# The mLSTM stage of a decoder step, rebuilt as a pipeline over its tiles

## What was changed

- Tile order is 4, 0, 1, 2, 3. Log weights alternate between PSUM banks 0 and 7, key-query products between 1-2 and 5-6; `DT`, `STb` and `Cp` have two buffers. TensorE makes log weights and key-query products of the next tile ahead of the sums of this one.
- GpSimd scales the keys, makes the masked sample queries `qmask` and values `vm` (now two of each, in `n_buf`) and scales the sample states; VectorE did all of these.
- The copies of keys and values are shared: ScalarE tiles 0, 2, 4, VectorE 1, 3. GpSimd clears only the columns and rows that need it, and the copies don't wait for that.
- An exponential of one column is put ahead of ScalarE's tiles. The sample state products lie behind the last tiles, in banks of their own.

Core of the diff:

```diff
+        ML_ORDER = (4, 0, 1, 2, 3)
         def ml_pool(g):
-            nc.gpsimd.wait_ge(S("phase_ended"), 3)
-            g(nc.gpsimd.memset(v1, 1.0))
-            g(nc.gpsimd.memset(Cp, 0.0))
-            g(nc.gpsimd.memset(h_buf[:, :], 0.0), S("ml_clear"))
+            po.wait_ge(S("phase_ended"), 3)
+            g(po.memset(v1.rearrange("p i (h d) -> p (i h) d", d=65)[:, :, HD:HD + 1], 1.0))
+            g(po.memset(HB[64:128, :, 4, :], 0.0))
+            g(po.memset(Cp[:, 0, :], 0.0), S("ml_clear"))
+            po.wait_ge(S("ml_GT"), 1)
+            ml_scale_keys_pool(g, 0)
+            for j in range(2):
+                po.wait_ge(S("ml_qs"), j + 1)
+                g(po.tensor_tensor(qmask[:, j], qs[:, j, SEQ:T].unsqueeze(1).to_broadcast([P, NB, NS_TOK]),
+                                   tb("segbt").rearrange("p (b t) -> p b t", b=NB), ALU.mult), S("ml_qmask"))
+            ml_scale_keys_pool(g, 1)
+            po.wait_ge(S("ml_kv_even"), 3)
+            ml_sample_values_pool(g, 0)
+            ml_scale_keys_pool(g, 2)
+            ml_sample_values_pool(g, 1)
+            ml_scale_keys_pool(g, 3)
+            ml_scale_keys_pool(g, 4)
+            po.wait_ge(S("ml_qs"), 3)
+            for j in range(2):
+                po.wait_ge(S("ml_Cs_read"), j + 1)
+                g(po.tensor_tensor(Cs[:, j], Cs[:, j], decb[:, j, 4:12].unsqueeze(2).to_broadcast([P, NB, 130]), ALU.mult),
+                  S("ml_Cs_scaled"))
...
         def ml_pe():
...
-            pe.wait_ge(S("ml_kv_out"), 5)
             for j in range(2):
-                wide(2 + 2 * j, pairsel(j, 32), RI)
-                last = pe.matmul(ps_buf[:, 6, 12 * j:12 * j + 12], pairsel(j), seg12[0:4, 1, :], start=True, stop=True)
...
+                pe.wait_ge(S("ml_kv_even"), j + 1)
+                pe.wait_ge(S("ml_kv_odd"), j + 1)
+                pe.matmul(ps_buf[:, 6, 12 * j:12 * j + 12], pairsel(j), seg12[0:4, 1, :], start=True, stop=True)
+                wide(2 + 2 * j, pairsel(j, 32), RI).then_inc(S("ml_spread"), 1)
+            pe.wait_ge(S("ml_GT"), 1)
+            ml_logd_pe(0)
+            pe.wait_ge(S("ml_qs"), 1)
+            ml_kq_pe(0)
+            pe.wait_ge(S("ml_kv_even"), 3)
+            ml_logd_pe(1)
+            pe.wait_ge(S("ml_qs"), 3)
+            ml_kq_pe(1)
+            ml_add_pe(0)
+            ml_num_pe(0)
+            for p_ in range(1, 5):
+                if p_ < 4:
+                    pe.wait_ge(S("ml_D"), p_)
+                    ml_logd_pe(p_ + 1)
+                    pe.wait_ge(S("ml_S"), p_)
+                    ml_kq_pe(p_ + 1)
+                ml_num_pe(p_)
+                if p_ < 4:
+                    ml_add_pe(p_)
+                if p_ == 3:
+                    ml_sample_add_pe(0)
+            ml_sample_add_pe(1)
...
         def ml_dve(v):
...
+            for p_ in range(1, 5):
+                ml_weights_dve(v, p_)
+                ml_out_dve(v, p_ - 1)
+                ml_state_dve(v, p_ - 1)
+            ml_sample_state_dve(v, 0)
+            ml_out_dve(v, 4)
+            ml_sample_state_dve(v, 1)
```

More of the change, by code:

```diff
@@ L191, in build @@
         FIRST = ("mix_norm", "proj_", "w_in_", "conv_", "shift_", "f_", "exp_args", "m_rows", "rows_", "m_out", "ml_",
-                 "rw_", "hn_")
-        SECOND = ("cmp_", "rope_", "at_", "sa_", "cw", "pages_", "qpages_", "qwin", "wo_", "w_out_", "ffn_norm", "moe_")
+                 "rw_", "hn_", "first_")
+        SECOND = ("cmp_", "rope_", "at_", "sa_", "cw", "pages_", "qpages_", "qwin", "wo_", "w_out_", "ffn_norm", "moe_", "next_")
         FFN_ONLY = ["ex_a", "ex_b", "ex_h", "ex_out_free", "ex_raw_free", "ex_raw_in_0", "ex_raw_in_1", "ex_raw_in_2", "ex_silu",
@@ L380, in build @@
         qs = sp2.take(2, T)
-        qmask = sp2.take(NB, NS_TOK)
         v1 = sp2.take(5, 260)
         wk = sp2.take(5, 256)
-        DT = sp2.take(512)
-        STb = sp2.take(512)
-        Cp = sp2.take(260)
+        DT = sp2.take(2, 512)
+        STb = sp2.take(2, 512)
+        Cp = sp2.take(2, 260)
         Cs = sp2.take(2, NB, 130)
-        vm = sp2.take(NB, 130)
         den = sp2.take(8)
+        exp_one = sp2.take(1)
+        sp2n = Space(n_buf, 0, KD * T)
+        vm = sp2n.take(2, NB, 130)
+        qmask = sp2n.take(2, NB, NS_TOK)
         hsq = Space(n_buf, 0, 1280).take(20, HD)
@@ L893, in rows_act @@
                 a(ac.activation(G[32:36, :], r(RT), ACT.Exp), S("rows_done"))
+        KV_BANK = (2, 3, 4, 5, 7)
+        ML_ORDER = (4, 0, 1, 2, 3)
         def ml_kv_act(a):
             ac = nc.scalar
-            ac.wait_ge(S("ml_clear"), 1)
-            for i, (t0, n) in enumerate(TILES):
+            for i in (0, 2, 4):
+                n = TILES[i][1]
                 ac.wait_ge(S("ml_kv"), i + 1)
@@ L901, in ml_kv_act @@
                 a(ac.copy(v1[0:n, i, :].rearrange("p (h d) -> p h d", h=4)[:, :, 0:HD],
-                          ps_buf[0:n, KV_BANK[i], 256:512].rearrange("p (h d) -> p h d", h=4)), S("ml_kv_out"))
-        KV_BANK = (2, 3, 4, 5, 7)
-        def ml_pool(g):
-            nc.gpsimd.wait_ge(S("phase_ended"), 3)
-            g(nc.gpsimd.memset(v1, 1.0))
-            g(nc.gpsimd.memset(Cp, 0.0))
-            g(nc.gpsimd.memset(h_buf[:, :], 0.0), S("ml_clear"))
+                          ps_buf[0:n, KV_BANK[i], 256:512].rearrange("p (h d) -> p h d", h=4)), S("ml_kv_even"))
@@ new lines, in ml_kv_dve @@
+        def ml_kv_dve(v):
+            ve = nc.vector
+            for i in (1, 3):
+                ve.wait_ge(S("ml_kv"), i + 1)
+                v(ve.tensor_copy(wk[:, i, :], ps_buf[:, KV_BANK[i], 0:256]))
+                v(ve.tensor_copy(v1[:, i, :].rearrange("p (h d) -> p h d", h=4)[:, :, 0:HD],
+                                 ps_buf[:, KV_BANK[i], 256:512].rearrange("p (h d) -> p h d", h=4)), S("ml_kv_odd"))
+        def ml_pool(g):
+            po = nc.gpsimd
+            po.wait_ge(S("phase_ended"), 3)
[20 more added lines that the diff above has]
+                  S("ml_Cs_scaled"))
@@ new lines, in ml_scale_keys_pool, with ml_sample_values_pool @@
+        def ml_scale_keys_pool(g, i):
+            n = TILES[i][1]
+            nc.gpsimd.wait_ge(S("ml_kv_odd" if i % 2 else "ml_kv_even"), i // 2 + 1)
+            rows_k = wk[0:n, i, :].rearrange("p (h d) -> p h d", h=4)
+            g(nc.gpsimd.tensor_tensor(rows_k, rows_k, GT[0:n, i, 32:36].unsqueeze(2).to_broadcast([n, 4, HD]), ALU.mult),
+              S("ml_wk"))
+        def ml_sample_values_pool(g, j):
+            g(nc.gpsimd.tensor_tensor(vm[0:64, j], v1[0:64, 4, 130 * j:130 * j + 130].unsqueeze(1).to_broadcast([64, NB, 130]),
+                                      tb("segsb", 64).unsqueeze(2).to_broadcast([64, NB, 130]), ALU.mult), S("ml_vm"))
@@ L924, in ml_pe @@
             last.then_inc(S("ml_cols"), 1)
-            pe.wait_ge(S("ml_kv_out"), 5)
             for j in range(2):
-                wide(2 + 2 * j, pairsel(j, 32), RI)
-                last = pe.matmul(ps_buf[:, 6, 12 * j:12 * j + 12], pairsel(j), seg12[0:4, 1, :], start=True, stop=True)
[L929 to L949, removed]
-                else:
[L951 to L980, removed]
@@ new lines, in ml_logd_pe, with ml_kq_pe @@
+        def ml_logd_pe(p_):
+            pe = nc.tensor
+            t0, n = TILES[ML_ORDER[p_]]
+            mask = mlp_h[:, :] if n == P else mls_h[0:n, :]
+            for h in range(4):
+                o = ps_buf[0:n, 7 * (p_ % 2), h * n:h * n + n]
+                pe.matmul(o, sel_h[:, h:h + 1].to_broadcast([P, n]), u_h[:, t0:t0 + n], start=True, stop=False)
+                last = pe.matmul(o, ident_h[0:n, 0:n], mask, start=False, stop=True)
+            last.then_inc(S("ml_logd"), 1)
+        def ml_kq_pe(p_):
+            t0, n = TILES[ML_ORDER[p_]]
+            for h in range(4):
+                j, f = h // 2, h % 2
+                last = nc.tensor.matmul(ps_buf[0:n, 1 + 4 * (p_ % 2) + f, j * n:j * n + n], cols[64 * f:64 * f + 64, CK + j, t0:t0 + n],
+                                        cols[64 * f:64 * f + 64, CQ + j, t0:t0 + n], start=True, stop=True)
+            last.then_inc(S("ml_kq"), 1)
@@ new lines, in ml_add_pe, with ml_num_pe @@
+        def ml_add_pe(i):
+            pe = nc.tensor
+            pe.wait_ge(S("ml_wk"), i + 1)
+            if i:
+                pe.wait_ge(S("ml_state"), i)
+            for j in range(2):
+                last = pe.matmul(ps_buf[:, 4, j * 130:j * 130 + 130], wk[:, i, 128 * j:128 * j + 128],
+                                 v1[:, i, 130 * j:130 * j + 130], start=True, stop=True)
+            last.then_inc(S("ml_add"), 1)
+        def ml_num_pe(p_):
+            pe = nc.tensor
+            i = ML_ORDER[p_]
+            t0, n = TILES[i]
+            if p_ == 0:
+                pe.wait_ge(S("ml_state_in"), 32)
+            else:
+                pe.wait_ge(S("ml_h"), p_)
+                if i:
+                    pe.wait_ge(S("ml_state"), i)
+            for j in range(2):
+                o = ps_buf[0:n, 3, j * 130:j * 130 + 130]
```

(120 more changed lines are left out.)

## What the kernel has to compute

```python
    def step(carry, inp):
        ...
        S = jnp.einsum('bhtd,bhsd->bhts', qb, kb) * jnp.exp(logd)
        inter = jnp.exp(b + m[..., None] - m_t)
        num = inter[..., None] * jnp.einsum('bhvd,bhtd->bhtv', C, qb) + jnp.einsum('bhts,bhsv->bhtv', S, vb)
        den = inter * jnp.einsum('bhd,bhtd->bht', n, qb) + jnp.sum(S, -1)
        h = num / jnp.maximum(jnp.abs(den), jnp.exp(-m_t))[..., None]
        ...
        C_new = dec[..., None, None] * C + jnp.einsum('bhs,bhsv,bhsd->bhvd', wgt, vb, kb)
        n_new = dec[..., None] * n + jnp.einsum('bhs,bhsd->bhd', wgt, kb)
```

## The kernel as it stood

| | us |
|---|---|
| median of 3 runs | 2735.63 (2732.9 to 2742.2) |
| profiled execution, its own time | 2744.73 |
| its span | 2742.8 |
| TensorE busy | 2443.8 (89%) |
| VectorE busy | 1765.3 (64%) |
| ScalarE busy | 1084.3 (40%) |
| GpSimd busy | 386.5 (14%) |

### Its profile

One profiled execution on the slowest core, in us unless ns is written; L12 is line 12 of the kernel. 1 busy time (PEld: TensorE's weight loads), 2 busy tenths in 40 slices (PEclk: granted clock), 3 DMA queues, 4 the chain that ended last, 5 costly groups with the idle time before them and its releaser, 6 DMA issues.

```text
span 2742.8 us, 39750 instructions
## 1 busy us (share of the span) xinstructions
PE 2443.8 (89%) x15754; PEld 2079.2 (76%) x15754; DVE 1765.3 (64%) x2100; ACT 1084.3 (40%) x1266; POOL 386.5 (14%) x172
## 2 busy tenths in 40 slices
PE   7996798797999999999868977985999999999993
PEld 7995686334999999999757753465788888888882
DVE  7884756514544144488567564243898989899895
ACT  4331001543422122332310026332777777777773
POOL 3330001001334344233200000022000000000001
PEclk9996988795999999999879878877999999999996
DMA  4210313401223353222030241012999999999993
GB/s 168 81 49 17 130 55 100 124 6 38 85 85 98 120 153 105 83 85 78 33 116 17 72 156 55 16 47 96 418 419 384 379 392 374 386 373 388 385 367 111
DMA packets 117307, 455.63 MB, mean 166 GB/s; under 512 B 13122, under 2 KB 47810, under 8 KB 87682
## 3 DMA queue, kind: packets, MB, share of 16 engines
q1 hardware_dynamic: 112194, 435.27, 43.6%
q0 software_dynamic: 2624, 9.44, 1.0%
q10 hardware_dynamic: 2304, 8.39, 0.7%
HBM read 414.81 MB, written 42.95 MB: 167 GB/s over the span
## 4 chain that ended last, share of the span: by engine, by line
PE 77%; DVE 13%; ACT 4%; issue 2%; DMA 1%; POOL 1%; another core or an unknown queue 1%; DVEq 0%; SPq 0%; ACTq 0%; POOLq 0%
PE ps_buf L507 28%; PE ps_buf L2485 12%; PE ps_buf L2489 6%; PE ps_buf L2516 6%; PE ps_buf L1266 3%; PE ps_buf L2522 3%; PE ps_buf L1301 3%; ACT arena L1846 2%; PE ps_buf L1762 2%; PE ps_buf L1796 1%; PE ps_buf L1254 1%; PE ps_buf L1949 1%; DVE cols_buf L739 1%; PE ps_buf L2500 1%; PE ps_buf L1751 1%
## 5 line engine op out<-in xcount | busy, mean ns | idle before, releaser
L2607 DVE TENSOR_TENSOR ring_lo<-ring,high_buf 128x2048 fp32r<-128x2048 f32 (+2 forms) x288 | 594.4, 2108 | 51.4 <-ACT high_buf L2563 48.3
L507 PE MATMUL ps_buf<-xh_buf,whl_buf 128*128 128x288 f32 x3392 | 600.5, 297 | 25.1 <-DMA tab<-d_tab 12.4
L2563 ACT CAST high_buf<-ring 128x2048 fp32r<-128x2048 f32 (+2 forms) x288 | 503.3, 1766 | 127.3 <-PE ps_buf L2489 68.9
L507 PEld LDWEIGHTS ps_buf<-xh_buf,whl_buf 128*128 128x128 f32 x3392 | 504.3, 190 | 32.2 <-issue 24.2
L495 POOL TENSOR_TENSOR whl_buf<-arena,whl_buf 128x1024 fp32r<-128x1024 f32 (+1 forms) x114 | 298.6, 2619 | 512.6 <-ACTq L158 512.3
L507 PE MATMUL ps_buf<-xl_buf,whl_buf 128*128 128x288 f32 x1696 | 366.6, 298 | 0.0
L492 ACT CAST whl_buf<-arena 128x1024 fp32r<-128x1024 f32 (+1 forms) x114 | 125.0, 1096 | 517.5 <-PE ps_buf L507 500.3
L2485 PE MATMUL ps_buf<-high_buf,xbh_buf 128*128 128x512 f32 (+1 forms) x768 | 290.8, 379 | 5.4 <-ACT high_buf L2563 5.4
L2485 PE MATMUL ps_buf<-high_buf,xbl_buf 128*128 128x512 f32 (+1 forms) x768 | 288.5, 376 | 0.0
L507 PEld LDWEIGHTS ps_buf<-xl_buf,whl_buf 128*128 128x128 f32 x1696 | 274.1, 190 | 0.0
L2489 PE MATMUL ps_buf<-ring_lo,xbh_buf 128*128 128x512 f32 (+1 forms) x768 | 195.6, 376 | 0.1
(11 more groups left out here) (541 smaller groups left out, 3601.6 us busy)
## 6 DMA issues: line engine op xcount, KB each, us to landing
ring<-d_moe_up SPq DMA_DIRECT2D x128, 1024.0 KB, 7.7
ring<-d_moe_dn SPq DMA_DIRECT2D x80, 1024.0 KB, 7.8
ring<-d_moe_up SPq DMA_DIRECT2D x64, 768.0 KB, 6.5
arena<-d_w_in SPq DMA_DIRECT2D x54, 512.0 KB, 3.5
arena<-d_w SPq DMA_DIRECT2D x44, 512.0 KB, 3.9
arena<-d_w SPq DMA_DIRECT2D x16, 704.0 KB, 4.1
arena<-d_pages_c SPq DMA_DIRECT2D x64, 128.0 KB, 2.1
cols_buf<-d_w_out SPq DMA_DIRECT2D x16, 512.0 KB, 3.5
```

What stands on the lines that cost most here:

```text
L507: last = nc.tensor.matmul(ps_buf[0:rows, b + a_, 0:HALF], w, m[:, a_ * HALF:(a_ + 1) * HALF], start=start, stop=stop)
L2563: ac.copy(high_part(n), ring[:, 2048 * slot:2048 * slot + unit_cols(n % BLOCK_UNITS)])\
L2607: ve.tensor_tensor(low_part(n), ring[:, at:at + unit_cols(n % BLOCK_UNITS)], high_part(n).bitcast(F32), ALU.subtract).then_inc(S("moe_lo"), 1)
```

## A guess before measuring

The prediction took the mLSTM stage as bound by engine-to-engine hand-over and a TensorE clock of 0.64. Savings of 6 (lead-in), 9 (prompt tiles) and 11 us (sample tile) gave 26 per layer, 52 in all: 2684 us, range 2664 to 2706.

## Timing with the edit

Faster: a run takes 2.3% less time than it did.

The time fell from 2736.09 us (median of 4 runs, 2732.9 to 2742.2) to 2674.35 us (median of 4, 2665.49 to 2679.41): a ratio of 0.9769, 95% interval 0.9751 to 0.9788, some 62 us. The profiled execution after took 2665.49 us (span 2663.7) against 2744.73.

A forecast was written before the change was run, and what follows sets the result against it.

The forecast's parts named there:

- 26 us per mLSTM stage: mLSTM stage, once per layer: lead-in 6 us, prompt tiles 9 and sample tile 11 saved, 52 us over two layers.
- 6 for the lead-in: Stage start: small clears, copies on two engines and no wait on them start TensorE's spread about 5.5 us earlier.
- 20 for the tiles together: Tile loop: 9 us saved on prompt tiles, taken as 2.2 per tile, and 11 us on the sample tile.
- The stage is bound by hand-over and a low clock: mLSTM stage, 68.62 us: bound by engine-to-engine hand-over and a TensorE clock of 0.64, not one engine's work.
- the clock taken half way: Prompt tiles: 0.9 to 3.4 us saved per tile between low and full clock, taken as 2.2.
- floor by VectorE: Prompt tile at full clock: VectorE's some 3.5 us stay as the floor, against 7.06 us per tile before.
- the floor by a slow TensorE: Prompt tile at low clock: TensorE's 6.1 us stay as the floor, against 7.06 us per tile before.
- At low clock throughout 16 us per stage, at high 36.: Whole stage: the clock sets the range of the saving, 16 us per layer if low throughout, 36 if high.
- GpSimd's 17 us hide.: Products moved to GpSimd: some 17 us per layer, spread over a stage of over 40, should hide.
- The way to a slower kernel: GpSimd's broadcast products take four times as long: serial chain some 70 us, stage about 76, time about 2750; slower 0.03.

## Review

### Why the prediction was right on the time and short on the stage

The prediction was 2684 us, 2664 to 2706, and the time is 2674.35: the direction and the range held. Its sum was 26 us per mLSTM stage; each stage in fact became 35.6 us shorter (68.6 to 33.0), so its terms were too small: 6 for the lead-in against 9.6, and 20 for the tiles together against 26.

The main cause is that the stage's chain of hand-overs between TensorE, ScalarE and VectorE was cut, not the clock of TensorE by itself. With the clock brought from 0.64 to 0.94 in the old kernel by products that nobody reads, the stage took 61.0 and 59.9 us, 7.7 and 9.1 less. Those products cost a little themselves and the sample tile's two state-by-query sums still ran slow (2.98 and 3.73 us in place of 2.0), but with both taken off the first stage is, by an estimate, still 57.7 us.

Each part undone alone in the new kernel cost, first and second layer: making the next tile's log weights and key-query products ahead 17.2 and 14.8 us (stages of 50.2 and 47.8), the short lead-in 10.4 in both (43.4), GpSimd's share of the products 7.9 and 8.1 (40.9 and 41.1). These are no shares that add up: each run also lost some of the clock (0.69 to 0.85 in place of 0.98), and when TensorE was kept occupied in the kernel that makes nothing ahead, 4.8 and 4.1 us came back. Of the 17.2 and 14.8, some 6 us lie in the last prompt tile, where that edit also puts a sample state product (3.83 us in the first layer) ahead of the tile's log weights.

Two parts were not tried by themselves: the sample tile put first, and the one-column exponential ahead of ScalarE's tiles. The latter moves a 1.28 us ACT_TABLE_LOAD, which stood between the first log weights and the first exponential (219.10 us before), beside the spread (211.21 us after); the prediction has no term for it.

- "The stage is bound by hand-over and a low clock, between barriers, so all of it counts." Right as far as the two traces go: 71.6 us went from the two stages, and the profiled execution became 79 us shorter. The medians fell by 62 (below).
- "Lead-in: the spread starts 5.5 us earlier, 6 us saved." The start is right (8.4 us after the barrier before, 2.9 after). The term is too small: the first log weights come 5.0 us after the barrier in place of 14.6 (219.07 less 204.48), 9.6 us less. With no idle before it the spread itself runs at clock 1.00, 2.2 us in place of 4.2, and the first log weights no longer wait 2.0 us for the scaled queries (217.07 to 219.07 before): the prediction left 0.5 us for both. Put alone into the old kernel the new lead-in saved 10.4 us of the first stage and 9.8 of the second.
- "Tiles and sample tile: 9 and 11 us, the clock taken half way." This is the step that failed. From the first log weights to the end of the stage it was 54.05 us before (219.07 to 273.12) and 28.0 after, 26 us less and not 20. The clock is 1.00 in the lead-in and the sample tile and 0.97 behind them: the tiles came out near their floor by VectorE (3.85 to 4.45 us each, with that floor put at some 3.5), not in the middle between that and the floor by a slow TensorE (6.1 us). The 3.5 still held the 0.42 us key scaling that goes to GpSimd; in the fastest of these tiles VectorE is busy 3.06 us. The Trainium skill's "TensorE: Matmul & The Clock Gate" (Part 1, What's actually happening) says that the clock has two levels and is let up by recent activity; by that, the denser stage would come out at the high one, and here it did (0.98 and 0.99). One stretch of another run, shown in the last section, went to the low level with TensorE occupied throughout.
- "At low clock throughout 16 us per stage, at high 36." The high end is what was measured, 35.6; how far the sample tile moves between the two ends was not worked out. But the range was not a price of the clock: in the old kernel, whose tiles are a chain of waits, a clock of 0.94 gave only 7.7 to 9.1 us back, and with the old lead-in put into the new one the clock fell to 0.50 and was back at 0.97 some 20 us after the barrier, at a cost of 2.9 us beside the later start.
- "GpSimd's 17 us hide." Right: 13.5 us (14.50 less 0.97 of clears) in a stage of 33, and its last product ends 8 us ahead of its use. The way to a slower kernel, products with broadcast operands four times as long, did not come: 1040 columns take 1.92 to 2.18 us. Back on VectorE they are 7.6 us of work and lengthen the stage by 7.9 and 8.1.

What stays open: the stages lost 71.6 us in the profiled executions, the medians differ by 62. Outside the two stages the eight profiled executions of all kernels took 2588 to 2605 us (2742.8 less 137.6 before, 2663.7 less 66.0 after), a spread larger than that difference and with no visible relation to the edit. Yet the changed kernel stands apart: for the six other kernels the median fell between 1 us less and 8 us more than their two stages did, for it alone 10 us less. So the four variants of the changed kernel with a part undone are only 6 to 18 us slower in the median, where their two stages are 16 to 32 us longer: in whole time a part was worth about half of what the stages show, or less. Only profiled executions have a trace, that of the changed kernel was its fastest (2665.49 us) and that of the kernel before slower than its four timed runs (2744.73 us); what the others did cannot be read.

### What to carry to other kernels

Where several engines pass one tile along, look for the wait that repeats once per tile and make the next tile's first steps ahead of it: here putting only the order back, with the second set of banks and buffers left in place, cost 15 to 17 us of a stage, though some 6 of them came in a tile where another product got in the way as well. Then ask which engine sets the new pace and move its work to an idle one even if that is slower there (GpSimd took 13.5 us for what VectorE did in 7.6, and 8 us of a stage were saved). A low granted clock is in part a symptom of the same waits (with the new lead-in alone the old loop began at full clock, and its first tile ran at 0.65): fill TensorE's idle with useless products to learn what it costs by itself before building on it.

### What the runs showed of the hardware beside that

VectorE's instructions with two inputs in SBUF were at times held until about the end of a running one of GpSimd. In the kernel without look-ahead and with added products, the timeline shows the same 260-column product of VectorE beside a 1040-column product of GpSimd and a tile later without one:

```profile
221.97 1.92 POOL L939 TENSOR_TENSOR arena<-arena,small 128x1040 f32<-128x1040 f32 x1 [0.24 <-POOL arena L946]
222.03 2.14 DVE L1132 TENSOR_TENSOR arena<-arena,tab 128x260 f32<-128x260 f32 x1
...
228.91 0.43 DVE L1132 TENSOR_TENSOR arena<-arena,tab 128x260 f32<-128x260 f32 x1
```

It takes 2.14 us in place of 0.43. The two score products behind it, with one input in PSUM, took 0.88 us beside GpSimd's next product (at 224.40) as they did with none running (at 235.73). In the changed kernel itself such holds are small: a four-column step of VectorE took 0.64 us in place of 0.16 at 220.98, beside a product of GpSimd that ended with it; without look-ahead, in the second layer, the same step took 1.67 us. The Trainium skill's "GPSIMD Engine Reference" (Specifications) says that GpSimd shares its SBUF interface with VectorE, with contention for instructions with two SBUF inputs; the 260-column product is one, and the trace agrees.

The granted clock also fell where no idle stands in the rows since the barrier. In the kernel without look-ahead, the sample tile of the first layer and then of the second:

```profile
211.00:217.00 6.00, 6.00 (x34) 5.25 (x34) 1.02 (x5) 1.24 (x4) 5.11 (x6) 0.50 0.00 1
...
1318.00:1324.00 6.00, 5.94 (x58) 5.19 (x59) 1.11 (x6) 1.24 (x4) 5.11 (x6) 1.00 0.01 3
```

TensorE is occupied for 6.00 of 6.00 us at 0.50 in one layer and for 5.94 at 1.00 in the other, behind the same instructions and a stretch of 6 us at 0.98 and 1.00. The first layer's stage is 2.4 us longer than the second's. What tells the two apart is not in the rows.
